# Input projection from raw rows, token tile by token tile, with the small inputs loaded apart

**Profiler page.** One profiled execution on the slowest core, in us unless ns is written; L12 is line 12 of the kernel. 1 busy time (PEld: TensorE's weight loads), 2 busy tenths in 40 slices (PEclk: granted clock), 3 DMA queues, 4 the chain that ended last, 5 costly groups with the idle time before them and its releaser, 6 DMA issues.

```text
span 553.8 us, 7079 instructions
## 1 busy us (share of the span) xinstructions
PE 498.9 (90%) x2438; PEld 308.9 (56%) x2438; DVE 312.7 (56%) x746; ACT 142.9 (26%) x247; POOL 73.8 (13%) x73
## 2 busy tenths in 40 slices
PE   2399999999999699963899999999999999999991
PEld 2288888888888588862334444344443444444440
DVE  3563946237846644246356675566755667545556
ACT  6434343434251433371010110101101011010115
POOL 8001735003401200013100000000000000000000
PEclk9599999999999799985999999999999999999997
DMA  8655333322122149684789999999999999990003
GB/s 253 155 215 198 83 94 94 93 78 76 61 78 72 39 176 407 252 352 136 305 367 395 370 367 367 405 393 366 371 365 400 390 368 362 370 379 1 0 2 152
DMA packets 29084, 130.22 MB, mean 235 GB/s; under 512 B 5424, under 2 KB 5584, under 8 KB 16768
## 3 DMA queue, kind: packets, MB, share of 16 engines
q1 hardware_dynamic: 24768, 123.74, 57.6%
q0 software_dynamic: 3104, 5.93, 3.4%
q10 hardware_dynamic: 1184, 0.19, 0.3%
HBM read 129.85 MB, written 4.19 MB: 242 GB/s over the span
## 4 chain that ended last, share of the span: by engine, by line
PE 87%; DVE 5%; DMA 5%; issue 2%; ACT 1%; ACTq 0%; POOLq 0%; DVEq 0%
PE ps_bank L1558 22%; PE ps_bank L1569 12%; PE ps_bank L1510 11%; PE ps_bank L1586 11%; PE ps_bank L1512 10%; PE ps_bank L1511 10%; DMA sb_gmix<-in_norm_mix_gain 4%; PE ps_bank L1551 3%; PE ps_bank L1395 2%; PE ps_bank L1406 2%; PE ps_bank L1477 1%; DVE sb_orow L1109 1%; PE ps_bank L1578 1%; DVE sb_outrow L1387 1%; DMA sb_xs<-hx_rows,sb_row_of 1%
## 5 line engine op out<-in xcount | busy, mean ns | idle before, releaser
L1558 PE MATMUL ps_bank<-sb_wgu,sb_xsT 128*64 128x512 f32 x512 | 127.6, 612 | 0.8 <-issue 0.8
L1306 DVE TENSOR_TENSOR sb_x<-ps_bank,sb_x 128x512 f32<-128x512 f32 x128 | 82.0, 684 | 58.3 <-PE ps_bank L1569 58.3
L1510 PE MATMUL ps_bank<-sb_w_hi,sb_hT_hi 128*128 128x512 f32 x192 | 77.9, 406 | 7.3 <-DVE sb_hT_lo L954 7.3
L941 DVE SCALAR_TENSOR_TENSOR sb_w_lo<-sb_w_raw,sb_gmix,sb_w_hi 128x512 fp32r<-128x512 f32 x48 | 41.8, 879 | 64.6 <-ACT sb_w_hi L672 64.4
L1512 PE MATMUL ps_bank<-sb_w_hi,sb_hT_lo 128*128 128x512 f32 x192 | 75.6, 394 | 0.0
L1511 PE MATMUL ps_bank<-sb_w_lo,sb_hT_hi 128*128 128x512 f32 x192 | 75.6, 394 | 0.0
L1558 PEld LDWEIGHTS ps_bank<-sb_wgu,sb_xsT 128*64 128x64 f32 x512 | 34.3, 138 | 57.1 <-issue 56.9
L1586 PE MATMUL ps_bank<-sb_wd,sb_actT 128*64 128x512 f32 x256 | 58.5, 597 | 3.5 <-issue 3.5
L1569 PE MATMUL ps_bank<-sb_y_hi,sb_spread_to 128*128 128x512 f32 x128 | 57.3, 448 | 0.2 <-DVE sb_x L1306 0.2
L672 ACT ACTIVATE sb_w_hi<-sb_w_raw,sb_gmix 128x512 fp32r<-128x512 f32 x48 | 34.5, 723 | 88.6 <-PE ps_bank L1512 50.3
L1569 PEld LDWEIGHTS ps_bank<-sb_y_hi,sb_spread_to 128*128 128x128 f32 x128 | 24.0, 187 | 53.8 <-issue 36.4
(11 more groups left out here) (184 smaller groups left out, 569.7 us busy)
## 6 DMA issues: line engine op xcount, KB each, us to landing
sb_wgu<-in_w_expert_gate_up SPq DMA_DIRECT2D x32, 1024.0 KB, 5.7
sb_wgu<-in_w_expert_up SPq DMA_DIRECT2D x32, 1024.0 KB, 8.5
sb_wd<-in_w_expert_down SPq DMA_DIRECT2D x32, 1024.0 KB, 10.8
sb_w_raw<-in_w_in SPq DMA_DIRECT2D x48, 256.0 KB, 2.8
sb_w_raw<-in_w_out SPq DMA_DIRECT2D x16, 256.0 KB, 3.0
sb_x<-in_x SPq DMA_DIRECT2D x4, 512.0 KB, 6.4
hx_rows<-sb_hx SPq DMA_DIRECT2D x4, 512.0 KB, 4.1
out<-sb_outrow SPq DMA_DIRECT2D x4, 512.0 KB, 2.7
```

The costliest lines, as they stand in the source:

```text
L941: ins = dve.scalar_tensor_tensor(dst, raw, gmix[:, k:k + 1], high.bitcast(F32), ALU.mult, ALU.subtract)
L1306: dve.tensor_tensor(to, banks[i % len(banks)][:, :], to, ALU.add).then_inc(sem, 1)
L1510: pe.matmul(dst, high[:, k, tokens(t)], w_hi[:, slot, :], start=first, stop=False)
L1558: ins = pe.matmul(gate_up_bank[half, :], xsT[:, k, half], wgu[slot][:, :, k, :], start=(k == 0), stop=(k == ND - 1))
```

**Timings so far.**

- time, median of 3 runs: 554.8 us (554.42 to 555.49)
- the profiled execution's own time: 555.68 us
- its span in the profile: 553.8 us
- mean granted TensorE clock: 0.956
- TensorE matmuls busy: 498.9 us, 90% of the span
- VectorE busy: 312.7 us, 56%
- ScalarE busy: 142.9 us, 26%
- chain that ended last: TensorE 87%, VectorE 5%, DMA 5%
- moved by DMA: 130.22 MB, mean 235 GB/s

**Computes.**

```python
def rmsnorm(x, gain):
    y = x * lax.rsqrt(jnp.mean(x * x, axis=-1, keepdims=True) + EPS)
    return y * gain

h = rmsnorm(x, norm_mix_gain)            # x: [512, 1024]
proj = h @ w_in                          # w_in: [1024, 3072], six blocks of 512 columns
q, k, v, gate, u, vs = split(proj)
ret = retention(q, k, v, gate, positions, ...)       # rotary angles from positions; silu(gate)
sgu = spatial_gating(gelu(u), gelu(vs), ...)
x = x + concat([ret, sgu]) @ w_out
x = x + hierarchical_moe(rmsnorm(x, norm_ffn_gain))  # 32 experts, top 2
return rmsnorm(x, final_norm_gain)
```

**Modification.** Only host-side layouts, loads, and the first part of each engine's program are changed:

- TensorE transposes the raw rows of `x`. The row's factor is applied when a projection block is read out of the banks (`scale=stat[:, 2, t]`).
- Block 0 runs token tile by token tile (all eight steps for tile 0, then for tile 1, and so on), and tile t+1 is transposed at step 4 of tile t. Four more raw, high and low buffers hold the rest of block 0's weights.
- The identity is loaded apart from the other constants, and the mix gain comes in an array that the host has laid out by row. Positions, router weights and other small inputs are packed by the host as well, and most are loaded once the weights' eight high parts exist.
- The loads of `x` are issued between those of the weights, and expert 0's weights after step 20's load in place of step 8's.
- Angles are made after block 0's low parts, squares are summed between the transposes of tiles 2 and 3, and the preparation of the router weights moves to step 15.

```diff
-        beside += [(2, ("wT",))]
+        beside += [(9, ("wT",))]
-        early = Banks(bk[2:6], s_earlyf, s_earlyr)
+        early = Banks(bk[4:8], s_earlyf, s_earlyr)
+        def slot_user(g):
+            return None if g < ND else g - ND if g < ND + RAW else g - RAW
+        def w_raw_of(g):
+            return first_raw[:, g - RAW, :] if RAW <= g < ND else w_raw[:, g % RAW, :]
...
 # SyncE
-            for t in range(NT):
+            def load_x(t):
                 sp.dma_start(x[:, t, :], A["x"][0, tokens(t), :]).then_inc(s_x[t], 16)
+            load_x(0)
...
-                sp.dma_start(w_raw[:, g % RAW, :], src).then_inc(s_raw[g % RAW], 16)
-                if g == 8:
+                sp.dma_start(w_raw_of(g), src).then_inc(raw_loaded(g), 16)
+                if g in (3, 7, 9):
+                    load_x({3: 1, 7: 2, 9: 3}[g])
+                if g == 20:
+                    wait_step(sp, ND - 1)
                     gate_up(0, 0, s_wgu[0])
                     down(0, 0, s_wd[0])
...
 # ScalarE
-            act.dma_start(const[:], A["constants"]).then_inc(s_const, 16)
-            act.dma_start(gmix[:], A["norm_mix_gain"].rearrange("a (k p) -> p (a k)", p=P),
-                          allow_slow_non_contiguous=True).then_inc(s_gmix, 16)
+            act.dma_start(const[:, 0:P], A["constants"][:, 0:P]).then_inc(s_ident, 16)
+            act.dma_start(gmix[:], A["mix_gain_by_row"]).then_inc(s_gmix, 16)
+            act.dma_start(const[:, P:], A["constants"][:, P:]).then_inc(s_const, 16)
...
+                    act.activation(dst[:, t, :], main.bank((b, t))[:, :], func,
+                                   scale=stat[:, 2, t:t + 1]).then_inc(main.done((b, t)), 1)
...
-            for t in range(NT):
-                act.wait_ge(s_x[t], 16)
-                sum_squares(t, 0, junk[:])
-                act.wait_ge(s_const, 16)
-                act.wait_ge(s_ss, t + 1)
-                deviation(0, slice(t, t + 1), stat[:, 0, t:t + 1], eps)
-                if t:
-                    for half in range(2):
-                        transposed_high("hT", hT_hi, t - 1, half)
-            act.wait_ge(s_gmix, 16)
-            w_high(0)
-            w_high(1)
+            for half in range(2):
+                transposed_high("hT", hT_hi, 0, half)
+            act.wait_ge(s_gmix, 16)
+            for g in range(4):
+                w_high(g)
             for half in range(2):
-                transposed_high("hT", hT_hi, NT - 1, half)
-            for g in range(2, NSTEP):
+                transposed_high("hT", hT_hi, 1, half)
+            for g in range(4, ND):
                 w_high(g)
+            for t in range(2, NT):
+                for part in (2 * t - 4, 2 * t - 3):
+                    act.wait_ge(s_x[part], 16)
+                    sum_squares(part, 0, junk[:])
+                for half in range(2):
+                    transposed_high("hT", hT_hi, t, half)
+            act.wait_ge(s_const, 16)
+            act.wait_ge(s_ss, NT)
+            deviation(0, slice(0, NT), stat[:, 0], eps)
+            act.wait_ge(s_mixr, 1)
+            for g in range(ND, NSTEP):
+                w_high(g)
+                if g == 9:
+                    rows(KB, qk_row, ACT.Copy)
...
 # GpSimd
+            pool.dma_start(pos_i[:], A["positions_by_tile"]).then_inc(s_pos, 16)
+            pool.wait_ge(s_whi, ND)
+            load(gffn[:], A["ffn_gain_by_row"])
+            load(wrt[:], A["router_by_row"])
...
 # VectorE
-            normalise(0)
-            normalise(1)
-            for t in range(NT):
-                if t == NT - 1:
-                    dve.wait_ge(s_gmix, 16)
-                    w_low(0)
-                    w_low(1)
-                for half in range(2):
-                    transposed_low("hT", hT_hi, hT_lo, t, half)
-                if t + 2 < NT:
-                    normalise(t + 2)
-            w_low(2)
-            w_low(3)
-            dve.wait_ge(s_small, SMALL)
+            for half in range(2):
+                transposed_low("hT", hT_hi, hT_lo, 0, half)
+            dve.wait_ge(s_gmix, 16)
+            for g in range(4):
+                w_low(g)
+            for half in range(2):
+                transposed_low("hT", hT_hi, hT_lo, 1, half)
+            for g in range(4, ND):
+                w_low(g)
+            dve.wait_ge(s_pos, 16)
+            dve.wait_ge(s_const, 16)
             own(dve.tensor_copy(pos_f[:], pos_i[:]))
             # ... the angles, as before
+            for t in range(2, NT):
+                for half in range(2):
+                    transposed_low("hT", hT_hi, hT_lo, t, half)
+            rstd(0, slice(0, NT), 1).then_inc(s_mixr, 1)
...
 # TensorE
-                    pe.wait_ge(s_h, t + 1)
-                    transposes(item, [hrow[:, t % 2, (4 * half + i) * P:(4 * half + i + 1) * P]
+                    pe.wait_ge(s_x[t], 16)
+                    transposes(item, [x[:, t, (4 * half + i) * P:(4 * half + i + 1) * P]
                                       for i in range(4)])
...
-            pe.wait_ge(s_const, 16)
-            todo = list(beside)
-            for g in range(-1, NSTEP + 1):
-                if g == 0:
-                    for t in range(NT - 2, NT):
+            pe.wait_ge(s_ident, 16)
+            for half in range(2):
+                do(("hT", 0, half))
+            for t in range(NT):
+                for g in range(ND):
+                    if g == 4 and t + 1 < NT:
                         for half in range(2):
-                            early.wait_read(pe, ("hT", t, half))
-                if 0 <= g < NSTEP and g % ND == 0:
+                            do(("hT", t + 1, half))
+                    step(g, (t,))
+            todo = [entry for entry in beside if entry[0] >= 0]
+            for g in range(ND, NSTEP + 1):
+                if ND <= g < NSTEP and g % ND == 0:
...
```

More of the change, by code:

```diff
@@ L71 @@
 LAST = NPAIR - GP * (NGROUP - 1)
-SMALL = 16 * 14
+SMALL = 16 * 9
 BLOCK_COL = [1, 0, 2, 5, 4, 3]
@@ L273, in build @@
         w_lo = place("w_lo", [P, RAW, R], F32R, arena + 16 * KiB)
+        first_raw = place("first_raw", [P, ND - RAW, R], F32, arena + 24 * KiB)
+        first_hi = place("first_hi", [P, ND - RAW, R], F32R, arena + 32 * KiB)
+        first_lo = place("first_lo", [P, ND - RAW, R], F32R, arena + 40 * KiB)
         xs = [place(f"xs{i}", [P, D], F32, arena + at_kib * KiB) for i, at_kib in enumerate((0, 20, 16))]
@@ L296, in build @@
         scT = place("scT", [P, 2, H, DH], F32, rows + 68 * KiB)
-        hrow = place("hrow", [P, 2, D], F32, rows + 32 * KiB)
         qk_row = place("qk_row", [P, NT, R], F32, rows + 32 * KiB)
@@ L331, in build @@
         s_x = [sem(f"x_loaded{t}") for t in range(NT)]
+        s_ident = sem("identity_loaded")
         s_const = sem("constants_loaded")
@@ L334, in build @@
         s_small = sem("small_inputs_loaded")
+        s_pos = sem("positions_loaded")
         s_sgw = sem("sgu_w_loaded")
@@ L337, in build @@
         s_raw = [sem(f"w_raw_loaded{i}") for i in range(RAW)]
+        s_first = [sem(f"first_block_raw_loaded{i}") for i in range(ND - RAW)]
         s_whi = sem("w_high_made")
@@ L342, in build @@
         s_sd = sem("deviation_made")
-        s_h = sem("normalised_rows_made")
+        s_mixr = sem("mix_scale_made")
         s_thi = sem("transposed_high_made")
@@ L539, in tokens, with w_hi_of, w_lo_of, wait_raw @@
             return slice(t * P, (t + 1) * P)
+        def slot_user(g):
+            return None if g < ND else g - ND if g < ND + RAW else g - RAW
+        def w_raw_of(g):
+            return first_raw[:, g - RAW, :] if RAW <= g < ND else w_raw[:, g % RAW, :]
+        def w_hi_of(g):
+            return first_hi[:, g - RAW, :] if RAW <= g < ND else w_hi[:, g % RAW, :]
+        def w_lo_of(g):
+            return first_lo[:, g - RAW, :] if RAW <= g < ND else w_lo[:, g % RAW, :]
+        def wait_raw(eng, g):
+            if RAW <= g < ND:
+                eng.wait_ge(s_first[g - RAW], 16)
+            else:
+                eng.wait_ge(s_raw[g % RAW], 16 * (1 if g < RAW else g // RAW))
+        def raw_loaded(g):
+            return s_first[g - RAW] if RAW <= g < ND else s_raw[g % RAW]
         def half_rows(half):
@@ L563, in _ @@
             for g, (b, k) in enumerate(STEPS):
-                if g >= RAW:
-                    sp.wait_ge(s_whi, g - RAW + 1)
-                    sp.wait_ge(s_wlo, g - RAW + 1)
+                if slot_user(g) is not None:
+                    sp.wait_ge(s_whi, slot_user(g) + 1)
+                    sp.wait_ge(s_wlo, slot_user(g) + 1)
                 if b < NB_IN:
@@ L666, in w_high @@
                 b, k = STEPS[g]
[L667 to L672, removed]
+                wait_raw(act, g)
+                if slot_user(g) is not None:
+                    wait_step(act, slot_user(g))
+                    act.wait_ge(s_wlo, slot_user(g) + 1)
+                act.activation(w_hi_of(g), w_raw_of(g), ACT.Copy,
```

(78 more changed lines are left out.)

**Effect.** Change in run time: -1.2%.

| | before | after |
|---|---|---|
| time, median | 554.61 us (554.17 to 555.49, 4 executions) | 547.8 us (546.34, 546.54, 549.06, 549.54) |
| span of the profiled execution | 553.8 us | 544.5 us |
| its own time | 555.68 us | 546.34 us |
| mean granted TensorE clock | 0.956 | 0.964 |
| first projection matmul | 25.75 us | 9.37 us |

The ratio is 0.9877 with a 95% interval of 0.9838 to 0.9915. The changed kernel is faster by about 7 us, and its median is 0.3 us above the upper end of the predicted range (547.5 us). The profiled execution is one of the two short ones: the spans of the four were 544.5 and 544.7 us at a mean clock of 0.964, and 547.3 and 547.7 us at 0.959. The median lies between these two groups, and no execution took that time.

What follows compares the result with a forecast made beforehand. The prediction took the start to be bound by one small load, the mix gain, with everything behind it a chain moving as a whole. It summed 554.8 - 12.8 (block 0) + 0.3 (new waits) = 542.3 us, range 538.5 to 547.5.

Steps and rivals of the forecast that it cites:

- the mix gain's load bound the start: Kernel start: one small load, landing at 20.82 us, holds the first projection matmul to 25.75 us.
- First matmul at 8.5 us: Block 0, tile 0: first projection matmul near 8.5 us, 17 us earlier, with the gain off the chain.
- A stand of TensorE at tile 1 of 2.5 us: Block 0, after twelve matmuls: TensorE idles about 2.5 us while tile 1 and then weights 4 to 7 are split.
- about 540 us without the stand: Whole kernel: time expected if TensorE did not idle at tile 1, about 540 us against 542.3 us.
- Block 0 ending at 37.6 us: End of block 0: near 37.6 us against 50.4, a gain of 12.8 us.
- a slow pace through tile 1: Block 0, tile 1: gaps in tile 0's feed keep TensorE slow, costing up to 4.8 us; sets the upper end.
- From block 1 on the work is the same: Everything behind block 0: expected to move as a whole, with unchanged work and small loads landing where there is room.
- 0.3 us left for new waits: From block 1 on: allowance of 0.3 us added to the forecast for new waits.
- the late supply of weights in blocks 1 and on: Blocks after the start: supply waits stall each in turn, some 15 us, giving 557 us; chance of slower 0.03.

**Why the prediction was wrong, and what the runs showed.**

Main cause of the measured outcome. The start of the kernel became shorter by 11.8 us (block 0, the projection's first 512 columns, ends at 38.7 us, before at 50.4 us), and of that some 2 to 3 us, in part of the executions 5 to 6, are given back while TensorE's granted clock is at its lower level, 1.2 in place of 2.4 GHz: at the first expert pair in both traced executions of the changed kernel, and in block 0 in one of them. The trace of a short execution ends 9.3 us earlier than before, that of a long one 5.7 us, and the medians differ by 6.8 us.

Point by point, on a forecast of 542.3 us with a range of 538.5 to 547.5 us, against 547.8 us measured. In what follows, the stand is the time in which TensorE is idle while tile 1's parts are made.

- That the mix gain's load bound the start: true as the last wait to end, but it was not most of the start. With that load alone made short in the kernel before, the first projection matmul came 5.2 us earlier (20.54 in place of 25.75 us). The other 11.2 us of the 16.4 came with the rest of the change (raw rows, tile 0 alone, the identity apart), whose parts were not run alone.
- First matmul at 8.5 us: it came at 9.4 us. The identity landed at 5.2 us, and the eight transposes of tile 0 took 2.0 us, where those of tile 2 took 0.9 us. Block 0's end came 1.1 us later than forecast, most of it from this.
- A stand of TensorE at tile 1 of 2.5 us, because tile 1 is transposed only after twelve matmuls: right, 2.2 us idle from about 15.2 to 17.5 us. With tile 1 transposed three steps earlier there was no stand, and block 0 ended 2.7 us earlier. The prediction gave about 540 us without the stand; the median was 545.0 us, and the traced execution again spent 11.4 us at 1.2 GHz around the first expert pairs.
- Block 0 ending at 37.6 us, a gain of 12.8 us: it ended at 38.7 us, a gain of 11.8, and in another execution at 41.2 us, a gain of 9.3. There the clock fell behind the stand, to 0.62 from 18 to 22 us, and that cost 2.5 us. The prediction had a slow pace through tile 1 as its upper end, at 4.8 us. It was right to fear it, had the price too high and the weight too low: of the four traces of kernels with the stand (two of them with fillers further on) three show the fall. In those three all twelve matmuls ahead of the stand came at the slow pace; in the fourth the pace had doubled before the stand. This term of the sum, 12.8 us, was thus too large by 1.0 us in one execution and by 3.5 us in the other.
- "From block 1 on the work is the same", with 0.3 us left for new waits: this is the step that failed. In place of 0.3 us, 2.2 us were lost in the short execution and 3.1 us in the long one. No new wait came: the late supply of weights in blocks 1 and on, which the prediction named as the way to a slower kernel, never stopped TensorE, and from 50 us to the first expert matmul its waits are the same in both kernels to 0.1 us. But work that is the same takes longer when the clock differs. From the first expert matmul to the down matmuls of the second pair, the kernel before took 30.95 us with 4.2 us at 1.2 GHz; the changed kernel took 33.1 and 34.1 us with 9.3 and 11.8 us at 1.2 GHz.

The two mis-sized terms, block 0 and what follows it, close the sum. The profiled execution of the kernel before took 555.7 us, 0.9 us above the median that the prediction started from. With this, 1.0 us for block 0 and 1.9 us for the experts the forecast of 542.3 becomes 546.1 us, against 546.3 us measured; with 3.5 and 2.8 us it becomes 549.5 us, against 549.9 us. The two short executions of the first measurement (546.3 and 546.5 us) lie inside the predicted range and the two long ones (549.1 and 549.5 us) outside, so on which side of the bound the median came is chance. That the sum was some 4 us too low even for the short ones is not.

That the clock and not the loads makes this difference rests on eight traces of the same stretch. Beside the two kernels, the second execution and the kernels with the gain's load or tile 1 altered, there are three with fillers: useless transposes (light) or useless matmuls of 256 columns (heavy), put into TensorE's waits in the routing and in the first pair. The table holds, for each, what was run, the time at 1.2 GHz in the 24 us from the first expert matmul (worked out from the clock of three stretches of 8 us as above), and the time to the second pair's down matmuls:

| kernel | at 1.2 GHz, us | first expert matmul to second pair's down, us |
|---|---|---|
| before | 4.2 | 30.95 |
| before, light fillers | 5.1 | 31.4 |
| changed, heavy fillers | 5.3 | 31.4 |
| changed, light fillers | 5.4 | 31.5 |
| changed | 9.3 | 33.1 |
| changed, tile 1 earlier | 11.4 | 33.8 |
| before, gain loaded by row | 11.8 | 34.1 |
| changed, another execution | 11.8 | 34.1 |

The time rises by some 0.4 us for each microsecond at 1.2 GHz, and the two that share 11.8 us have different starts and the same time. The first pair's 32 matmuls alone show it more sharply. They took 9.1 to 10.0 us in the eight traces; with half of the time at 1.2 GHz in their first 8 us taken off, each of the eight comes to 7.0 to 7.1 us, so whatever the loads added to them differs by less than 0.1 us. With the light fillers the second low stretch vanished, the changed kernel's median fell by 2.9 us to 544.1 us, though the spans of its four executions (540.1 to 544.7 us) spread as much as without them, and the filled kernels differ by 11.8 us in their medians (555.9 and 544.1 us). The 11.8 us are the whole lead of the changed kernel when routing ends (11.6 us in the traces). Part of this agreement is luck, as the profiled pair of filled kernels differs by 10.2 us.

The Trainium skill, on the page "TensorE: Matmul & The Clock Gate", in the section on the HAM clock gate, says that the throttled state is the default and that activity releases it, and that the same kernel sees a different number of slow matmuls from run to run. The traces agree: the changed kernel's first nine matmuls came at the slow pace in one execution, and all twelve ahead of the stand in another. The page adds that for modelling this ramp is under 1% of a typical span. Here the spread of the changed kernel's spans, which holds the later falls of the clock too, is 4.1 us, 0.7%, and it is more than half of the gain of 6.8 us.

What stays open. Why the second low stretch of the changed kernel ends at about 266.2 us in one execution and at about 271.5 us in another was not tried. No experiment here sets the moment at which the clock rises; the fillers only took one stretch away. Why the kernel before, with its later start, had only one such stretch in its trace is open too: with the gain's load made short, the same kernel had the long second stretch. Of the 26 later executions of the kernel before, 12 took 556.7 to 559.5 us, six of these with a mean clock of 0.963 to 0.966 that is above that of the profiled one; the clock alone does not explain these, and none was traced. Against these later executions the changed kernel's second median, 547.0 us, is a gain of 8.0 us, so the gain itself is known to a microsecond or so only. And with fillers the first pair's 32 matmuls still took 9.6 to 9.8 us. No run had them at full clock, so the 7.0 to 7.1 us for that case are an estimate from the table's traces.

**What to carry to other kernels.**

A gain at the start of a kernel can shrink further on where no new wait appears: look at each place further on where TensorE idles and then works densely, and allow there for a different granted clock, from the spread of several traces and not from one. Where one engine serves transposes, their split parts and the weights' parts in a fixed order, issue the transposes as early as their input lands; here three steps earlier took away the stand of 2.2 us, and the one trace of that kernel shows no fall of the clock behind it. Look at small loads as well: a 4 KB load of single elements can stand longer on the path than 512 KB of rows (20.8 us against 6.4 us here).

**What was not expected of the hardware.**

- The mix gain, 4 KB of single 4-byte elements on ScalarE's queue, took 20.8 us to land; as rows of 32 bytes it took 4.7 us in the changed kernel and 5.7 us with the other small loads of before still there.
- Useless transposes of 128 columns that kept TensorE 77% busy by the records (9.28 of 12 us) went with a clock of 0.50 in the 12 us ahead of the first expert matmul of the kernel before. In the changed kernel the same fillers went with 0.78 (7.05 us busy), and matmuls of 256 columns with 0.93 (6.68 us busy). The busiest of the three had the lowest clock.
- The clock fell again after 6 us at 1.00 in which TensorE was 3.0 us busy (244 to 250 us, with useless matmuls of 256 columns in the waits), some 1.5 us before the first pair's matmuls began.
